# State space stage: decay differences of eight heads in one vector instruction, a clamp on ScalarE, and the causal mask moved into the C.B block

## The chip, the cores and the metric

The kernel runs on one core of one Trainium2 chip. The metric is the device time of one execution in microseconds (us); lower is better. Three runs of the kernel before gave 2155.07, 2155.57 and 2157.61 us, so the median is 2155.57 us.

## The reference, cut to what matters

The program is one layer of a streaming encoder: a gated feed-forward block, a token mixer with three kinds of heads, an output projection and a second feed-forward block, over 1024 prompt tokens and 64 sample tokens (1088 in all, width 1024). The change touches only the state space heads of the mixer (eight heads of 64 channels, two B/C groups of 128 states). Within a block of tokens they compute, for query position l and key position s,

```
acum  = cumsum(dt * A)                                  # decreasing along the tokens
cb    = einsum('bclgn,bcsgn->bclsg', Cm, Bm)            # one block per group, shared by 4 heads
seg   = acum[l] - acum[s]
decay = where(s <= l, exp(seg), 0)                      # one block per head
y_intra = einsum('bclsh,bcsh,bcshp->bclhp', cb * decay, dt, x)
```

and add the part that comes from the state carried over from earlier blocks. `cb` belongs to a group, `decay` to a head; the causal condition is the same for all heads.

## The kernel before, in words

The state space stage works on nine tiles of tokens, `TILES`: eight of 128 and one of 64. Each engine runs its own program in order, and semaphores order them against each other. All data is float32.

For tile j, **TensorE** (`ssd_pe`, `front`) broadcasts `acum` of each head over the partitions into two PSUM banks (eight pairs of products, L1720), transposes B, two small columns (`tk`: acum and dt of the tile's tokens) and x (L1726 to L1731). `back(j)` then forms the part from the carried state (L1765), the new state (L1771) and the part inside the tile (L1778); `cb(j+1)` forms the two C.B blocks in PSUM bank 4 (L1739); every second tile from the third on there are sums of squares for a norm (L1750). `front(j+1)` is ahead of `back(j)` in TensorE's program.

**VectorE** (`ssd_dve`) runs, for each tile j, `decays(j)`, `state(j-1)`, `operands(j)`:

- `decays`: copies `tk` out of PSUM (L1900), makes `de` (L1902), then eight instructions, one for each head, that read 128x128 differences from PSUM, subtract the head's column of `tk` and add the mask `msl` (0 where causal, -1e30 elsewhere) into `seg` (L1904);
- `state`: decays the carried state (L1913, both inputs in SBUF), adds the new part (L1917, one input in PSUM), and forms `yt` (L1924, four instructions, an input in PSUM);
- `operands`: x times dt (L1935), `de` times dt (L1938, both inputs in SBUF, eight columns), x times that (L1939), then two instructions of four heads each that multiply `seg` by the C.B block, which they read from PSUM (L1944).

**ScalarE** (`ssd_act`): exponentials of `de` (L1818), of the broadcast `acum` into `ea` (L1822), of `seg` in place (L1825), a copy of B (L1827); in some tiles squares (L1804), a logarithm and an exponential for the norm (L1811, L1814), and one cast of a finished mixer tile (L1834, tiles 2 to 5). A set of activation tables is loaded once at the start of the stage (L1798).

**GpSimd** (`ssd_pool`), in the loop over j: `carried(j+1)`, which multiplies C by `ea` in two instructions (L1965) as soon as `ea` of tile j+1 is there; the gate `z` times `yt` of tile j (L1983); for j = 4, 6 and 8 a norm over 256 tokens (L1975); for j = 2 to 5 the low part of a finished mixer tile (L1989). All of these read and write SBUF. So while VectorE is in tile J, GpSimd does `carried(J)` and then the rest of index j = J-1.

`M.dve(...)` records an instruction on a chain of VectorE and makes the engine wait for its end before the next one; `K.act(...)` does the same on ScalarE. `scratch` is a buffer of 1820 columns, of which this stage uses 0 to 1535 (`ysq`, `yrms`).

After the stage TensorE makes the output projection (`out_pe`) and then the second feed-forward block.

Of the kernel before, what the change touches and what calls it, by code (L numbers as in the profile page):

```python
# [23 lines left out]
ALU = mybir.AluOpType  # L24
ACT = mybir.ActivationFunctionType
# [4 lines left out]
P = 128  # L30
# [11 lines left out]
BIG = 1e30  # L42
LOG_EXP = "natural_log_exp_and_others"

SSD_H, SSD_P, SSD_N = 8, 64, 128
# [68 lines left out]
C_ID, C_B64, C_MSL, C_MQK, C_GM, C_BM, C_SEL, C_ONE = 0, 128, 256, 384, 512, 640, 896, 1920  # L114
# [8 lines left out]
def wait(e, sem, value):  # L123

    if value > 0:
        e.wait_ge(sem, value)
# [1572 lines left out]
def y_after(j, lag):  # L1699

    c, odd = divmod(j - lag - 1, 2)
    return c if not odd and 0 <= c < NYP - 2 else None
# [93 lines left out]
def ssd_act(K, e, M):  # L1796
    nc = K.nc
    nc.scalar.preload_act_table_set(LOG_EXP)  # L1798

    def square(c):  # L1800
        a, b = Y_PIECES[c]
        e.wait_ge(M.y2, min(2 * c + 2, NTT))
        wait(e, M.yss, c)
        nc.scalar.activation(K.ysq[:, :, :b - a], K.z[:, :, a:b], ACT.Square).then_inc(M.ysq, 1)  # L1804

    def rms(c):

        w = Y_PIECES[c][1] - Y_PIECES[c][0]
        e.wait_ge(M.yss, c + 1)
        wait(e, M.ynorm, c)  # L1810
        nc.scalar.activation(K.yrms[:, :, :w], K.ps[:, 7].rearrange("p (g q) -> p g q", g=2)[:, :, :w], ACT.Ln,  # L1811
                             bias=K.eps[:, 0:1], scale=1.0 / 256).then_inc(M.yln, 1)
        e.wait_ge(M.yln, c + 1)
        nc.scalar.activation(K.yrms[:, :, :w], K.yrms[:, :, :w], ACT.Exp, scale=-0.5).then_inc(M.yrs, 1)  # L1814

    for j, (a, r) in enumerate(TILES):
        e.wait_ge(M.de0, j + 1)
        nc.scalar.activation(K.de[:r, 0:8], K.de[:r, 0:8], ACT.Exp).then_inc(M.de1, 1)  # L1818
        e.wait_ge(M.seg, j + 1)
        wait(e, M.cea, j - 1)  # L1820
        wait(e, M.hupd, j - 1)
        nc.scalar.activation(K.ea[:, j % 2, :, :r],  # L1822
                             K.psf[:, :1024].rearrange("p (h q) -> p h q", h=SSD_H)[:, :, :r],
                             ACT.Exp).then_inc(M.ea, 1)
        nc.scalar.activation(K.seg[:r, j % 2, :, :r], K.seg[:r, j % 2, :, :r], ACT.Exp).then_inc(M.eseg, 1)  # L1825
        wait(e, M.hst_mm, j)
        nc.scalar.copy(K.btok[:r, :], K.ps[:r, 3, 0:256]).then_inc(M.b_read, 1)  # L1827
        if y_after(j, 2) is not None:
            square(y_after(j, 2))
        if y_after(j, 3) is not None:  # L1830
            rms(y_after(j, 3))
        if j >= 2 and j - 2 < len(MIX_EARLY):
            k = MIX_EARLY[j - 2]
            nc.scalar.copy(K.nh[:, k], mixed_tile(K, k)).then_inc(M.mhi_early, 1)  # L1834
    square(NYP - 2)
    e.wait_ge(M.h_read, NTT)
    e.wait_ge(M.y_mm, NTT)
    e.wait_ge(M.hupd, NTT)
    e.wait_ge(M.hst_mm, NTT)
    ssd_hi(K, e, M, 0)  # L1840
    rms(NYP - 2)
    square(NYP - 1)
    ssd_hi(K, e, M, 1)
    rms(NYP - 1)
    ssd_hi(K, e, M, 2)
# [39 lines left out]
def ssd_dve(K, e, M):  # L1885
    nc = K.nc
    V = nc.vector
    e.wait_ge(M.xc, 16)
    e.wait_ge(M.proj_mm, IN_START[IN_STEPS])
    V.memset(K.H[:], 0.0).then_inc(M.H, 1)  # L1890
    pa = K.psf[:, :1024].rearrange("p (h q) -> p h q", h=SSD_H)
    heads = lambda t, r: t[:r].rearrange("p (h q) -> p h q", h=SSD_H)
    hv = K.H[:].rearrange("p (h q) -> p h q", h=SSD_H)

    def decays(j):
        a, r = TILES[j]
        e.wait_ge(M.a_mm, j + 1)
        e.wait_ge(M.b_mm, j + 1)

        V.tensor_copy(K.tk[:r, :], K.ps[:r, 3, 256:272]).then_inc(M.sm_read, 1)  # L1900
        e.wait_ge(M.sm_read, j + 1)
        V.tensor_tensor(K.de[:r, 0:8], pa[:r, :, r - 1], K.tk[:r, 0:8], ALU.subtract).then_inc(M.de0, 1)  # L1902
        for h in range(SSD_H):
            ins = V.scalar_tensor_tensor(out=K.seg[:r, j % 2, h, :r], in0=pa[:r, h, :r], scalar=K.tk[:r, h:h + 1],  # L1904
                                         in1=K.msl[:r, :r], op0=ALU.subtract, op1=ALU.add)
        ins.then_inc(M.seg, 1)

    def state(j):

        a, r = TILES[j]  # L1910
        e.wait_ge(M.h_read, j + 1)
        dst = K.Hp if j == TP // P - 1 else K.H
        V.tensor_tensor(K.ht[:].rearrange("p (h q) -> p h q", h=SSD_H), hv,  # L1913
                        K.ea[:, j % 2, :, r - 1:r].to_broadcast([P, SSD_H, SSD_P]), ALU.mult).then_inc(M.hupd, 1)
        e.wait_ge(M.hupd, j + 1)
        e.wait_ge(M.hst_mm, j + 1)
        V.tensor_tensor(dst[:], K.ht[:], K.ps[:, 6], ALU.add).then_inc(M.hst_read, 1)  # L1917
        if j == TP // P - 1:
            e.wait_ge(M.cache, 16 * (5 + GLA_H))
            V.tensor_copy(K.H[:], K.Hin).then_inc(M.H, 1)  # L1920
        e.wait_ge(M.y_mm, j + 1)
        wait(e, M.y2, j)
        for u in range(4):
            ins = V.scalar_tensor_tensor(out=K.yt[:, u, :r], in0=K.xc[:, u, a:a + r],  # L1924
                                         scalar=K.vec[:, V_D + u:V_D + u + 1], in1=K.ps[:, 5, P * u:P * u + r],
                                         op0=ALU.mult, op1=ALU.add)
        ins.then_inc(M.y1, 1)

    def operands(j):

        a, r = TILES[j]
        e.wait_ge(M.x_mm, j + 1)
        wait(e, M.hst_read, j)
        px = K.ps[:r, 2].rearrange("p (h q) -> p h q", h=SSD_H)
        V.tensor_tensor(heads(K.xdt, r), px, K.tk[:r, 8:16].rearrange("p (h o) -> p h o", o=1)  # L1935
                        .to_broadcast([r, SSD_H, SSD_P]), ALU.mult).then_inc(M.xdt, 1)
        e.wait_ge(M.de1, j + 1)
        M.dve(V.tensor_tensor(K.de[:r, 8:16], K.de[:r, 0:8], K.tk[:r, 8:16], ALU.mult))  # L1938
        V.tensor_tensor(heads(K.xde, r), px, K.de[:r, 8:16].rearrange("p (h o) -> p h o", o=1)  # L1939
                        .to_broadcast([r, SSD_H, SSD_P]), ALU.mult).then_inc(M.x_read, 1)  # L1940
        e.wait_ge(M.eseg, j + 1)
        e.wait_ge(M.cb2_mm, j + 1)
        for u in range(2):
            ins = V.tensor_tensor(K.seg[:r, j % 2, 4 * u:4 * u + 4, :r], K.seg[:r, j % 2, 4 * u:4 * u + 4, :r],  # L1944
                                  K.ps[:r, 4, P * u:P * u + r].rearrange("p (o q) -> p o q", o=1)
                                  .to_broadcast([r, 4, r]), ALU.mult)
        ins.then_inc(M.m, 1)

    for j in range(NTT):
        decays(j)  # L1950
        if j:
            state(j - 1)
        operands(j)
    state(NTT - 1)
# [45 lines left out]
def mixed_tile(K, k):  # L2000
    return K.z[:, k] if k < 4 else K.gg[:, k - 4] if k < 6 else K.fq[:, k - 6]
# [291 lines left out]
def hybrid_layer(nc, i, o):  # L2293
    with ExitStack() as ctx:
        K = Core()
        K.nc, K.second = nc, second

        def at(name, col, shape, dt=F32):
            return nc.alloc_sbuf_tensor_at("sb_" + name, [P] + shape, dt, offset=SB0 + 4 * col)
# [10 lines left out]
        c = K.const  # L2310
# [51 lines left out]
        scratch = at("scratch", 29856, [5 * W])  # L2362
# [2 lines left out]
        K.lnv = scratch[:, 4 * W:]  # L2365
        K.qz = scratch[:, :2 * P].rearrange("p (s n) -> p s n", s=2)
        K.ysq = scratch[:, :1024].rearrange("p (t n) -> p t n", t=4)
        K.yrms = scratch[:, 1024:1536].rearrange("p (g n) -> p g n", g=2)
        K.whi, K.wlo = at("whi", 31680, [2, STEP], F32R), at("wlo", 35776, [2, STEP], F32R)
        K.wraw_mix = at("wraw", 39872, [STEP])  # L2370
# [17 lines left out]
        u = U0 + 5 * T  # L2388
# [20 lines left out]
        M = MixSems(sem, "mix_")  # L2409
# [213 lines left out]
def shape_constants():  # L2623

    c = np.zeros((P, NCONST), np.float32)
    r = np.arange(P)
    c[:, C_ID:C_ID + P] = np.eye(P)
    c[:, C_ONE:C_ONE + P] = 1.0
    c[:, C_B64:C_B64 + P] = r[:, None] // 64 == r[None] // 64
    c[:, C_MQK:C_MQK + P] = np.where(r[None] <= r[:, None], 0.0, -BIG)  # L2630
    c[:, C_MSL:C_MSL + P] = np.where(r[:, None] <= r[None], 0.0, -BIG)
    c[:, C_GM:C_GM + P] = (r[:, None] <= r[None]) & (r[:, None] // GLA_L == r[None] // GLA_L)
    c[:, C_BM:C_BM + 256] = r[:, None] // GLA_K == np.arange(256)[None] // GLA_V
    for h in range(SSD_H):
        c[SMALL_DT + h, C_SEL + h * P:C_SEL + (h + 1) * P] = 1.0
    for h in range(FOX_H):
        c[SMALL_FF + h, C_SEL + h * P:C_SEL + (h + 1) * P] = -8.0
    return c
# [107 lines left out]
```

## Time and profile before

| | us |
|---|---|
| median of three runs | 2155.57 |
| the profiled execution | 2153.6 |
| its span, first to last instruction | 2151.8 |
| state space stage in it, first product to first product of the output projection | 1236.4 to 1318.8 |

The span is the time between the first and the last instruction on the core; the rest of the profiled execution's time, 1.8 us, lies around it. All positions given later are us from the start of the span. An instruction's row gives its start, its length, and in brackets how long its engine had been idle before it and what ended that. Lengths of neighbouring instructions of one engine overlap a little, because the next one starts before the last one's results have landed; the distance from start to start is called its step below.

### The profile page before, as it was taken

What the parts mean: (1) busy time and instruction counts of PE and PEld (TensorE: products, weight loads), DVE (VectorE), ACT (ScalarE), POOL (GpSimd) and SP (SyncE); (2) the same over time, 40 slices, a digit from 0 to 9 for tenths busy, and PEclk for the clock granted to TensorE, in tenths of its full rate; (3) what the DMA queues carried; (4) which work ended last, traced back from release to release, by engine and by line L of the source; (5) the groups of instructions that cost most, each with busy time, mean ns of one, the idle gap of its engine ahead of it and who ended that gap; (6) DMA issues with size and microseconds to landing.
All of it is one profiled execution on the core that took longest, in us unless ns stands there. A gap on an engine that the chain in (4) does not pass through costs nothing.

```text
span 2151.8 us, 36157 instructions
## 1 busy us (share of the span) xinstructions
PE 2065.5 (96%) x15199; PEld 1984.3 (92%) x15199; DVE 1254.3 (58%) x1808; ACT 772.7 (36%) x1215; POOL 268.4 (12%) x333
## 2 busy tenths in 40 slices
PE   6899999999999989999999988988999999999999
PEld 6899999999999979668889977988999999999999
DVE  6755655556766554455555196257555556566764
ACT  4433333334333343553242243233333333333331
POOL 2000000000000430231221054200000000000000
PEclk9999999999999989999999999999999999999999
DMA  4222222236865331101011102312223222368664
GB/s 144 76 81 96 107 96 83 96 122 252 349 244 203 137 144 57 43 1 40 21 41 40 41 5 113 122 41 76 81 96 118 90 96 87 145 250 335 233 218 161
DMA packets 56289, 257.24 MB, mean 120 GB/s; under 512 B 6280, under 2 KB 10728, under 8 KB 46784
## 3 DMA queue, kind: packets, MB, share of 16 engines
q1 hardware_dynamic: 41888, 194.44, 24.7%
q0 software_dynamic: 14240, 60.49, 7.2%
q8 instruction: 121, 1.98, 0.4%
q14 instruction: 40, 0.33, 0.0%
HBM read 195.78 MB, written 59.12 MB: 118 GB/s over the span
## 4 chain that ended last, share of the span: by engine, by line
PE 76%; issue 11%; DVE 8%; DMA 2%; ACT 2%; POOL 1%; SPq 0%; ACTq 0%; DVEq 0%; POOLq 0%
PE ps L167 68%; PE ps L1220 2%; PE ps L1259 2%; PE ps L1232 1%; DVE sb_nrm L304 1%; POOL sb_rms L187 1%; DMA sb_h_raw<-h_kept 1%; DVE sb_x L411 1%; DVE sb_xl L452 1%; DVE sb_seg L1904 1%; DMA sb_down_raw<-wb 1%; DVE sb_xl L400 1%; DVE sb_x L438 1%; DVE sb_h_lo L885 1%; DMA sb_h_first_raw<-h_kept 1%
## 5 line engine op out<-in xcount | busy, mean ns | idle before, releaser
L167 PE MATMUL ps<-sb_xh,sb_up_hi 128*128 128x272 f32 x2480 | 719.8, 290 | 34.4 <-ACT sb_u L560 15.1
L167 PE MATMUL ps<-sb_xl,sb_up_hi 128*128 128x272 f32 x2480 | 719.2, 290 | 0.0
L167 PE MATMUL ps<-sb_xh,sb_up_lo 128*128 128x272 f32 x2480 | 716.8, 289 | 0.0
L167 PEld LDWEIGHTS ps<-sb_xh,sb_up_hi 128*128 128x128 f32 x2480 | 472.2, 190 | 37.8 <-issue 25.1
L167 PEld LDWEIGHTS ps<-sb_xh,sb_up_lo 128*128 128x128 f32 x2480 | 471.6, 190 | 0.0
L167 PEld LDWEIGHTS ps<-sb_xl,sb_up_hi 128*128 128x128 f32 x2480 | 471.3, 190 | 0.0
L167 PE MATMUL ps<-sb_h_hi,sb_down_hi 128*128 128x272 f32 x1188 | 342.2, 288 | 3.0 <-DVE sb_down_lo L830 3.0
L167 PE MATMUL ps<-sb_h_hi,sb_down_lo 128*128 128x272 f32 x1188 | 343.5, 289 | 0.0
L167 PE MATMUL ps<-sb_h_lo,sb_down_hi 128*128 128x272 f32 x1188 | 341.4, 287 | 0.0
L167 PE MATMUL ps<-sb_nh,sb_whi 128*128 128x362 f32 (+1 forms) x696 | 232.4, 334 | 6.3 <-ACT sb_fq L1067 4.4
L167 PE MATMUL ps<-sb_nl,sb_whi 128*128 128x362 f32 (+1 forms) x696 | 230.6, 331 | 0.0
L167 PE MATMUL ps<-sb_nh,sb_wlo 128*128 128x362 f32 (+1 forms) x696 | 230.3, 331 | 0.0
L167 PEld LDWEIGHTS ps<-sb_h_hi,sb_down_hi 128*128 128x128 f32 x1188 | 223.4, 188 | 3.7 <-DVE sb_down_lo L830 3.7
L167 PEld LDWEIGHTS ps<-sb_h_lo,sb_down_hi 128*128 128x128 f32 x1188 | 223.8, 188 | 0.0
L167 PEld LDWEIGHTS ps<-sb_h_hi,sb_down_lo 128*128 128x128 f32 x1188 | 223.2, 188 | 0.0
L351 ACT CAST sb_up_hi<-sb_up_sum 128x512 fp32r<-128x512 f32 x168 | 104.2, 621 | 253.8 <-PE ps L167 239.9
L357 DVE TENSOR_TENSOR sb_up_lo<-sb_up_raw,sb_up_hi 128x512 fp32r<-128x512 f32 x134 | 92.2, 692 | 130.7 <-ACT sb_up_hi L351 130.7
L824 ACT CAST sb_down_hi<-sb_down_raw 128x1408 fp32r<-128x1408 f32 x54 | 74.2, 1375 | 261.0 <-PE ps L167 213.9
L167 PEld LDWEIGHTS ps<-sb_nh,sb_whi 128*128 128x128 f32 x696 | 132.7, 191 | 10.2 <-ACT sb_fq L1067 4.7
L934 DVE SCALAR_TENSOR_TENSOR sb_x<-ps,sb_x 128x544 f32<-128x544 f32 x96 | 65.4, 720 | 129.2 <-PE ps L167 126.6
L357 DVE TENSOR_TENSOR sb_up_lo<-sb_up_sum,sb_up_hi 128x512 fp32r<-128x512 f32 x168 | 114.0, 689 | 34.0 <-ACT sb_up_hi L351 33.9
L167 PEld LDWEIGHTS ps<-sb_nl,sb_whi 128*128 128x128 f32 x696 | 132.7, 191 | 0.1
(296 smaller groups left out, 2793.8 us busy)
## 6 DMA issues: line engine op xcount, KB each, us to landing
sb_down_raw<-wb SPq DMA_DIRECT2D x92, 704.0 KB, 5.3
sb_up_raw<-wa SPq DMA_DIRECT2D x44, 1024.0 KB, 4.8
sb_h_raw<-h_kept SPq DMA_DIRECT2D x60, 544.0 KB, 6.2
sb_wraw<-wm SPq DMA_DIRECT2D x17, 1024.0 KB, 4.8
h_kept<-sb_hs_b POOLq DMA_DIRECT2D x20, 816.0 KB, 4.8
h_kept<-sb_hbuf POOLq DMA_DIRECT2D x42, 272.0 KB, 2.3
h_kept<-sb_hs_a POOLq DMA_DIRECT2D x20, 544.0 KB, 3.2
sb_h_first_raw<-h_kept SPq DMA_DIRECT2D x10, 544.0 KB, 4.7
```

Source lines behind the costliest of these rows:

```text
L167: mm = K.nc.tensor.matmul(out, a, b, start=first and n == 0, stop=last and n == 2, skip_group_check=loose)
L187: K.nc.gpsimd.tensor_tensor(K.rms[:, a:b], K.rms[:, a:b], K.sqs[:, (o - NPC) % 2, :b - a], ALU.add).then_inc(N.f.added, 1)
L304: K.nc.vector.scalar_tensor_tensor(out=K.nrm[:, n % 4, :b - a], in0=K.x[:, k, a:b], scalar=K.vec[:, gain + k:gain + k + 1], in1=K.rms[:, a ...
L351: K.nc.scalar.copy(K.ahi[:, n % RING], up_weight(K, n)).then_inc(N.f.ahi, 1)
L357: K.nc.vector.tensor_tensor(K.alo[:, n % RING], up_weight(K, n), K.ahi[:, n % RING].bitcast(F32), ALU.subtract).then_inc(N.f.alo, 1)
L400: K.nc.vector.tensor_tensor(K.xl[:, q, kk], K.x[:, k, cols], K.xh[:, q, kk].bitcast(F32), ALU.subtract).then_inc(N.f.xlo, 1)
L411: K.nc.vector.scalar_tensor_tensor(out=K.x[:, k, cols], in0=K.x[:, k, cols], scalar=K.vec[:, gain + k:gain + k + 1], in1=K.rms[:, cols], o ...
L438: K.nc.vector.tensor_tensor(out, a, b, ALU.subtract).then_inc(N.f.xsum, 1)
L824: K.nc.scalar.copy(down_slot(K, g)[0][:], down_raw(K, g, 0)).then_inc(N.f.bhi, 1)
L934: K.nc.vector.scalar_tensor_tensor(out=x, in0=bank2(K, 2 * (g % 4)), scalar=0.5 * sign, in1=x, op0=ALU.mult, op1=ALU.add).then_inc(N.f.x_u ...
L1220: mm = nc.tensor.matmul(K.psf[:r, 1024 * (u % 2) + k:1024 * (u % 2) + k + n], q, rhs, start=True, stop=True)
L1259: mm = nc.tensor.matmul(K.ps[o:o + 64, 6 + u % 2, :r], v, K.pt[:w, u % 2, i, :r], start=i == 0, stop=i == len(tiles) - 1)
```

## The change

The eight `decays` instructions of a tile become one that covers all heads, subtracts the other way round (`tk` minus the broadcast, so causal entries are positive) and adds no mask. ScalarE clamps the result at zero (Relu, chained by `K.act`) and takes the exponential with scale -1. The constant `msl` becomes 1 where causal and 0 elsewhere. In `operands` a new chained instruction multiplies the two C.B blocks by `msl` and puts them into SBUF (`cbm`, columns 1536 to 1791 of `scratch`); the two multiplications of `seg` read `cbm` in place of PSUM. The wait for the C.B block comes ahead of the wait for the exponential.

```diff
-        nc.scalar.activation(K.seg[:r, j % 2, :, :r], K.seg[:r, j % 2, :, :r], ACT.Exp).then_inc(M.eseg, 1)
+        K.act(nc.scalar.activation(K.seg[:r, j % 2, :, :r], K.seg[:r, j % 2, :, :r], ACT.Relu))
+        nc.scalar.activation(K.seg[:r, j % 2, :, :r], K.seg[:r, j % 2, :, :r], ACT.Exp, scale=-1.0).then_inc(M.eseg, 1)
@@ decays
-        for h in range(SSD_H):
-            ins = V.scalar_tensor_tensor(out=K.seg[:r, j % 2, h, :r], in0=pa[:r, h, :r], scalar=K.tk[:r, h:h + 1],
-                                         in1=K.msl[:r, :r], op0=ALU.subtract, op1=ALU.add)
-        ins.then_inc(M.seg, 1)
+        V.tensor_tensor(K.seg[:r, j % 2, :, :r], K.tk[:r, 0:8].rearrange("p (h o) -> p h o", o=1)
+                        .to_broadcast([r, SSD_H, r]), pa[:r, :, :r], ALU.subtract).then_inc(M.seg, 1)
@@ operands
+        e.wait_ge(M.cb2_mm, j + 1)
+        M.dve(V.tensor_tensor(K.cbm[:r, :, :r], K.ps[:r, 4, :2 * P].rearrange("p (u q) -> p u q", u=2)[:, :, :r],
+                              K.msl[:r, :r].rearrange("p (o q) -> p o q", o=1).to_broadcast([r, 2, r]), ALU.mult))
         e.wait_ge(M.eseg, j + 1)
-        e.wait_ge(M.cb2_mm, j + 1)
         for u in range(2):
             ins = V.tensor_tensor(K.seg[:r, j % 2, 4 * u:4 * u + 4, :r], K.seg[:r, j % 2, 4 * u:4 * u + 4, :r],
-                                  K.ps[:r, 4, P * u:P * u + r].rearrange("p (o q) -> p o q", o=1)
-                                  .to_broadcast([r, 4, r]), ALU.mult)
+                                  K.cbm[:r, u, :r].rearrange("p (o q) -> p o q", o=1).to_broadcast([r, 4, r]),
+                                  ALU.mult)
@@ buffers and constants
+        K.cbm = scratch[:, 1536:1536 + 2 * P].rearrange("p (u q) -> p u q", u=2)
-    c[:, C_MSL:C_MSL + P] = np.where(r[:, None] <= r[None], 0.0, -BIG)
+    c[:, C_MSL:C_MSL + P] = r[:, None] <= r[None]
```

## Rows read from the trace of the kernel before

**Rows 1.** The chain that ended last, from 1319 us: start, length, what.

```profile
1319.04 97.63 PE ps L167 x576
```

**Rows 2.** Busy time of the engines in the state space stage.

```profile
core 0: us, PE busy (x) PEld busy (x) DVE busy (x) ACT busy (x) POOL busy (x), PEclk, DMA share, GB/s
1236.00:1316.00 80.00, 67.95 (x608) 55.79 (x608) 72.99 (x193) 36.90 (x57) 50.41 (x36) 0.98 0.04 11
```

**Rows 3.** VectorE's waits for other engines, 1250 to 1310: total, times, longest.

```profile
DVE sb_H L1917 <- PE ps L1771: 0.3, 1, 0.3
DVE sb_yt L1924 <- PE ps L1778: 0.3, 1, 0.3
```

**Rows 4.** Timeline of VectorE in tile 3: start, length, instruction.

```profile
1261.88 0.17 DVE L1900 COPY sb_tk<-ps 128x16 f32<-128x16 f32 x1
...
1262.16 2.15 DVE L1904 SCALAR_TENSOR_TENSOR sb_seg<-ps,sb_tk,sb_const 128x128 f32<-128x128 f32 x8
1264.23 0.68 DVE L1913 TENSOR_TENSOR sb_ht<-sb_H,sb_ea 128x512 f32<-128x512 f32 x1
...
1267.18 0.81 DVE L1938 TENSOR_TENSOR sb_de<-sb_de,sb_tk 128x8 f32<-128x8 f32 x1
1268.03 0.69 DVE L1939 TENSOR_TENSOR sb_xde<-ps,sb_de 128x512 f32<-128x512 f32 x1
1268.64 1.27 DVE L1944 TENSOR_TENSOR sb_seg<-sb_seg,ps 128x512 f32<-128x512 f32 x2
1269.83 0.17 DVE L1900 COPY sb_tk<-ps 128x16 f32<-128x16 f32 x1
```

**Rows 5.** The lines with like instructions elsewhere: length min/median/max in ns, place.

```profile
L158 DVE TENSOR_TENSOR sb_wlo<-sb_wraw,sb_whi x34: 1218/1221/1995, 745.8 to 1372.8; 128x1024 fp32r<-128x1024 f32 x34
L1647 DVE TENSOR_TENSOR sb_gd<-ps,sb_const x17: 404/424/425, 1055.9 to 1080.6; 128x256 f32<-128x256 f32 x17
```

**Rows 6.** Timeline of VectorE, last tile: the eight instructions.

```profile
1302.89 1.61 DVE L1904 SCALAR_TENSOR_TENSOR sb_seg<-ps,sb_tk,sb_const 64x64 f32<-64x64 f32 x8
```

**Rows 7.** Timeline of GpSimd while VectorE is in tiles 3 to 7.

```profile
1265.44 2.53 POOL L1965 TENSOR_TENSOR sb_cea<-sb_xc,sb_ea 128x512 f32<-128x512 f32 x2 [4.20 <-ACT sb_ea L1822]
1267.91 1.28 POOL L1983 TENSOR_TENSOR sb_z<-sb_z,sb_yt 128x512 f32<-128x512 f32 x1
1269.14 2.51 POOL L1989 TENSOR_TENSOR sb_nl<-sb_fq,sb_nh 128x1088 fp32r<-128x1088 f32 x1
...
1285.04 2.37 POOL L1975 TENSOR_TENSOR sb_z<-sb_z,sb_scratch 128x1024 f32<-128x1024 f32 x1
1287.36 2.50 POOL L1989 TENSOR_TENSOR sb_nl<-sb_gg,sb_nh 128x1088 fp32r<-128x1088 f32 x1
1289.83 2.96 POOL L1965 TENSOR_TENSOR sb_cea<-sb_xc,sb_ea 128x512 f32<-128x512 f32 x2
```

**Rows 8.** Timeline of VectorE beside the two long GpSimd instructions of tile 6.

```profile
1285.99 2.15 DVE L1904 SCALAR_TENSOR_TENSOR sb_seg<-ps,sb_tk,sb_const 128x128 f32<-128x128 f32 x8
1288.06 2.35 DVE L1913 TENSOR_TENSOR sb_ht<-sb_H,sb_ea 128x512 f32<-128x512 f32 x1
```

**Rows 9.** Timelines of VectorE and GpSimd in the norm ahead of the mixer.

```profile
757.06 1.10 DVE L304 SCALAR_TENSOR_TENSOR sb_nrm<-sb_x,sb_vec,sb_rms 128x364 f32<-128x364 f32 x2 [3.67 <-ACT sb_rms L204]
758.67 1.81 DVE L304 SCALAR_TENSOR_TENSOR sb_nrm<-sb_x,sb_vec,sb_rms 128x364 f32<-128x364 f32 x2
758.77 1.31 POOL L290 TENSOR_TENSOR sb_nl<-sb_nrm,sb_nh 128x364 fp32r<-128x364 f32 x1 [2.12 <-ACT sb_nh L281]
```

**Rows 10.** All of those VectorE instructions, grouped by line: busy, mean ns | idle before.

```profile
L304 DVE SCALAR_TENSOR_TENSOR sb_nrm<-sb_x,sb_vec,sb_rms 128x362 f32<-128x362 f32 (+1 forms) x24 | 20.5, 896 | 3.7 <-ACT sb_rms L204 3.7
```

**Rows 11.** Timeline of ScalarE in tile 3, and the stage's one table load.

```profile
1264.34 1.02 ACT L1822 ACTIVATE sb_ea<-ps 128x1024 f32<-128x1024 f32 x1 [1.86 <-DVE sb_seg L1904]
1265.27 1.05 ACT L1825 ACTIVATE sb_seg<-sb_seg 128x1024 f32<-128x1024 f32 x1
...
L1798 ACT ACT_TABLE_LOAD  x1: 1283/1283/1283, 1236.1 to 1236.1; - x1
```

## The prediction

> **What bounds the kernel now.** First I asked which engine the time hangs on outside the changed stage. After it the chain of waits is TensorE without a gap for almost 100 us [rows 1], and nothing in that part waits for a VectorE or GpSimd instruction of the state space stage other than through the stage's end. So whatever the stage gains or loses is kept one for one, and only the stage has to be read.
>
> Inside the stage TensorE is busy 68 of 80 us, VectorE 73, ScalarE 37 and GpSimd 50 [rows 2]. The 73 contain the start and the end of the stage; between 1250 and 1310 us VectorE waits for another engine's result for 0.6 us in all [rows 3]. It is the bound, and a tile lasts as long as VectorE's program for it: 1269.83 - 1261.88 = 7.95 us in tile 3 [rows 4]. The reader is to see one thing more in those rows. L1938 handles eight columns and takes 0.81 us. It ends when GpSimd's pair L1965 ends, 1265.44 + 2.53 = 1267.97 [rows 4, 7]. That time is a wait, though no list of waits has it.
>
> **The change part by part.** All sums are against the profiled execution (2153.6 us, span 2151.8); it is 2.0 us below the median, so the difference found is added to 2155.57.
>
> *Eight instructions become one.* From the first of the eight to the next instruction it is 1264.23 - 1262.16 = 2.07 us [rows 4]. No row has one 128x1024 subtraction with one input in PSUM and a broadcast column; nearest are 1.22 us for a 128x1024 operation on SBUF [rows 5] and the eight as they are, 2.15 us. I take 1.22, because the 128x512 pairs with one input in PSUM (L1939, L1944) last 0.64 to 0.69 each [rows 4], the rate of [rows 5]. Neighbours overlap: two L1944 of some 0.68 end after 1.27, so 0.09 is shared, and the step is 1.13. Saved: 0.94 in each of eight tiles. In the last tile the eight last 1.61 [rows 6], a step of 1.52, and one instruction of 512 elements has a step of 0.59, which saves 0.93. Together -8.5 us.
>
> *The C.B block is masked into SBUF.* A 128x256 product of PSUM and a constant takes 0.42 us [rows 5]. It is chained: the chained L1938 ends at 1267.99 and L1939 starts at 1268.03 [rows 4], so the overlap of 0.09 is lost and 0.04 is added. Against a step of 0.33 that makes 0.45 in each of eight tiles and some 0.3 in the last: +3.9 us. Queued behind this new wait are the two multiplications, then the next tile's copy of `tk`. The C.B wait that is moved ahead of the exponential's costs nothing: TensorE forms that block right behind the products for which L1924 of the same tile waits, and three more instructions stand between L1924 and the mask. Without that cover VectorE would wait here for TensorE directly, which it does for 0.6 us in 60 now [rows 3].
>
> Alone, these two parts give -8.5 + 3.9 = -4.6 us.
>
> *The rule that every instruction empties the pipe.* The rows above show neighbours overlapping by 0.09 us. The Trainium skill, "VectorE: DVE Perf Modes", section "The DRAIN you can't avoid", says that the next instruction does not start until the last one has left the pipe, and that a semaphore between two costs nothing extra. By that the eight would cost their full lengths (8 x 0.34 = 2.7), the chained mask no more than 0.42, and the two parts together would give -9.9 instead of -4.6. The trace does not bear it out: eight instructions of 0.34 us end after 2.15 [rows 4].
>
> *The multiplications of `seg` get both inputs from SBUF.* This is the part that decides. L1913 has both inputs in SBUF; beside an idle GpSimd it takes 0.68 us [rows 4], but in tile 6 it takes 2.35, from 1288.06 to 1290.41, while GpSimd's L1989 runs to 1289.86 [rows 7, 8]. It sat out the other engine's whole instruction and needed 0.55 more. The GpSimd pair behind it took 2.96 instead of 2.53 [rows 7]: it waited in turn. In the same stretch the eight L1904, with an input in PSUM, kept 2.15 us beside L1975 and L1989 [rows 7, 8], and L1944 kept 1.27 beside L1983 and L1989 [rows 4, 7]. So a VectorE instruction with two SBUF inputs and a GpSimd instruction exclude each other, and one with an input in PSUM does not care. The change moves L1944 from the second kind to the first.
>
> Where does it land? In tile 3 everything up to the mask comes 0.94 earlier, GpSimd's work too, since it hangs on `ea`, which hangs on `seg`. L1983 then ends 1269.19 - 0.94 = 1268.25. The first multiplication is asked for at 1268.64 - 0.94 + 0.45 = 1268.15, waits 0.1, and loses nothing of note (0.55 after the release against a step of 0.59). But at 1268.25 GpSimd asks for L1989 too, ahead of the second multiplication, which only comes up when the first is through. Who wins is shown by the norm ahead of the mixer: two L304 back to back take 1.10 us, and 1.81 when one L290 of GpSimd, asked for 0.1 us after the first started, falls between them [rows 9]. Over all 24 L304 the mean is 0.90 against 0.59 for one that does not wait [rows 9, 10]: nearly every second one is held up. So L1989 goes in, and the second multiplication waits 2.51 - 0.04 = 2.47 us, on the engine that bounds the stage.
>
> L1989 follows L1983 in tiles 3, 4 and 6, L1975 (2.37, wait 2.33) in tiles 5 and 7 [rows 7]; two more L1989 and one more L1975 have the same lengths. Tiles 1, 2 and 8 have neither. That is 3 x 2.47 + 2 x 2.33 = +12.1 us. One wait becomes shorter: the L1989 behind tile 5's L1975 now starts when tile 5's second multiplication is through, so L1913 of tile 6, 0.28 + 1.13 = 1.41 after the tile's start, waits 2.47 - 1.41 = 1.06 instead of 2.35 - 0.68 = 1.67: -0.6.
>
> *The clamp on ScalarE.* It adds 1.05 us, the length of L1825 on the same tile, and a chained gap [rows 11]. Then `ea` (step 0.93), Relu (1.05 + 0.04) and the exponential (1.05) end 3.1 us after `seg`. VectorE needs the result after L1913, L1917, L1924, L1935, L1938, L1939 and the mask, 1268.64 - 1264.23 + 0.45 = 4.9 us after `seg` [rows 4]. Cover 1.8 us: nothing. If ScalarE came late by more than that, every microsecond would land on VectorE.
>
> **The sum** is -4.6 + 12.1 - 0.6 = +6.9 us: 2153.6 becomes 2160.5, and the median 2155.57 becomes **2162.5**. Late next is nothing: TensorE, with 68 us of work in 80 [rows 2], gets `seg` 2.5 us later in five tiles, but the L1924 that uses its products stands behind the same wait on VectorE.
>
> **The rivals.** (a) *The pair keeps its place.* If the second multiplication follows the first without GpSimd getting in between, nothing is paid but 0.1 us a tile; GpSimd's long instruction starts 1.1 us later. In tile 6 that hurts: L1913 comes up 1.1 + 1.4 = 2.5 after L1983's end, L1989 ends 1.1 + 2.33 + 2.47 = 5.9 after it, a wait of 3.4 against 1.7 now. Then -4.6 + 0.5 + 1.7 = -2.4: 2153.2. For it: VectorE's queue is full at that moment. Against it: [rows 9]. It decides from the point where a second instruction issued back to back wins over one that waits. That the broadcast input doesn't count as an SBUF input gives -4.6, 2151.0; against it, L1913 has a broadcast input too.
>
> (b) *The single instruction is no faster than the eight*, because a column repeated 128 times or two PSUM banks slow it. Then 8.5 us are not saved: +15.4, 2171. Against it: L1939 has a broadcast column and PSUM and takes 0.69 for 512, and L1822 reads the same two banks in 1.02 us [rows 4, 11].
>
> (c) *Relu needs another set of tables.* The stage has one load, 1.28 us [rows 11]. Two more in each tile would lengthen the 3.1 us after `seg` to 5.7, 0.8 more than the cover of 4.9 allows, in nine tiles: +7, so 2169.5. The Trainium skill, "ScalarE: Activation LUTs", section "Table sets: the hidden batching unit", says that relu is in every set, by which no load is added; no row here has a Relu.
>
> **How the numbers follow.** The forecast has 0.76, (a) 0.15, (b) 0.04, (c) 0.05. Within the forecast the wait of each of five tiles may be off by 0.3, the mask by 0.1 in nine tiles, L1938 of a tile may just miss its place ahead of L1983 (+1.2), and TensorE, which idles longer, may be granted less than the 0.98 of [rows 2] (no row prices that; 1 us is allowed for it): 2158.0 to 2167.5. That holds 8 in 10 with a part of the others between. About 4.3 us (0.2%) is what a measurement of this kernel can tell from no change: slower 0.82, within 0.13 (most of (a)), faster 0.05.
>
> **What would show it right or wrong.** Right: one DVE instruction of about 1.22 us at the decays; a mask of 0.42; the two multiplications of `seg` no longer 1.27 in a pair but some 3.7 in tiles 3 to 7, ending 0.55 after a GpSimd instruction's end, and about 1.3 in tiles 1, 2 and 8; tile lengths near 7.4 and 9.9 instead of 7.95; no new wait for ScalarE. Wrong: the pair at 1.27 everywhere (rival a), an instruction over 2 us at the decays (b), table loads between the activations (c), or VectorE waiting for `seg` from ScalarE.

## The result and the profile after

The changed kernel takes 2160.49 us (median of 12 runs, 2157.84 to 2166.11) against 2155.43 for the kernel before in 12 runs of the same session: ratio 1.0026, interval 1.0018 to 1.0035. It is slower, by 5.1 us. Forecast were 2162.5 us, with a range of 2158.0 to 2167.5, and slower as the likeliest sign. The profiled execution has a span of 2157.5 us, 5.7 more than before.

First comes the row that answers to [rows 1], from the chain of waits of the kernel after (start, length, what). TensorE's gapless stretch begins 6.2 us later than before.

```profile
1325.28 98.09 PE ps L167 x576
```

The busy time of the engines in the stage, as in [rows 2]:

```profile
core 0: us, PE busy (x) PEld busy (x) DVE busy (x) ACT busy (x) POOL busy (x), PEclk, DMA share, GB/s
1236.00:1322.00 86.00, 71.55 (x608) 57.26 (x608) 79.11 (x139) 45.92 (x66) 53.13 (x36) 0.95 0.04 10
```

Six microseconds have been added to the stage and about the same to VectorE's busy time (72.99 in [rows 2]), although VectorE has 54 instructions fewer. So some of its instructions became longer. The timeline of VectorE in tile 3, which answers to [rows 4], and of the later instruction that answers to [rows 8], shows which (start, length, instruction):

```profile
1259.30 1.29 DVE L1945 TENSOR_TENSOR sb_seg<-sb_seg,sb_scratch 128x512 f32<-128x512 f32 x2
1260.52 0.17 DVE L1901 COPY sb_tk<-ps 128x16 f32<-128x16 f32 x1
...
1260.80 1.21 DVE L1904 TENSOR_TENSOR sb_seg<-sb_tk,ps 128x1024 f32<-128x1024 f32 x1
1261.93 0.68 DVE L1912 TENSOR_TENSOR sb_ht<-sb_H,sb_ea 128x512 f32<-128x512 f32 x1
...
1264.88 0.80 DVE L1937 TENSOR_TENSOR sb_de<-sb_de,sb_tk 128x8 f32<-128x8 f32 x1
1265.72 0.69 DVE L1938 TENSOR_TENSOR sb_xde<-ps,sb_de 128x512 f32<-128x512 f32 x1
1266.33 0.41 DVE L1941 TENSOR_TENSOR sb_scratch<-ps,sb_const 128x256 f32<-128x256 f32 x1
1266.77 3.58 DVE L1945 TENSOR_TENSOR sb_seg<-sb_seg,sb_scratch 128x512 f32<-128x512 f32 x2
1270.28 0.16 DVE L1901 COPY sb_tk<-ps 128x16 f32<-128x16 f32 x1
...
1291.08 1.58 DVE L1912 TENSOR_TENSOR sb_ht<-sb_H,sb_ea 128x512 f32<-128x512 f32 x1
```

The difference takes 1.21 us where the eight took 2.15, and the next instruction starts 1.13 after it. The mask takes 0.41 and starts the pair 0.44 later. The pair, L1945, takes 1.29 in tile 2 and 3.58 in tile 3. GpSimd's timeline beside it, which answers to [rows 7]:

```profile
1265.62 1.28 POOL L1984 TENSOR_TENSOR sb_z<-sb_z,sb_yt 128x512 f32<-128x512 f32 x1
1266.86 2.94 POOL L1990 TENSOR_TENSOR sb_nl<-sb_fq,sb_nh 128x1088 fp32r<-128x1088 f32 x1
...
1286.37 2.83 POOL L1976 TENSOR_TENSOR sb_z<-sb_z,sb_scratch 128x1024 f32<-128x1024 f32 x1
```

L1984 ends at 1266.90, 0.13 after the pair was asked for. L1990, asked for at 1266.86, takes 2.94 instead of 2.51: it waited 0.43 for the first multiplication. It ends at 1269.80, and the pair ends at 1270.35, 0.55 later. The two engines took turns: L1984, first multiplication, L1990, second multiplication. The pairs of tiles 3 to 7 take 3.58, 3.59, 3.45, 3.58 and 3.45 us, 11.2 more than five of 1.28 together.

VectorE's waits, 1236 to 1322 (total, times, longest), and ScalarE in tile 3, which answers to [rows 11]:

```profile
DVE sb_seg L1945 <- ACT sb_seg L1826: 1.5, 1, 1.5
DVE sb_yt L1923 <- PE ps L1778: 0.4, 2, 0.3
```

```profile
1262.04 1.03 ACT L1822 ACTIVATE sb_ea<-ps 128x1024 f32<-128x1024 f32 x1 [0.92 <-DVE sb_seg L1904]
1262.96 1.05 ACT L1825 ACTIVATE sb_seg<-sb_seg 128x1024 f32<-128x1024 f32 x1
1264.05 1.06 ACT L1826 ACTIVATE sb_seg<-sb_seg 128x1024 f32<-128x1024 f32 x1
```

No load of a table stands between `ea`, the clamp (L1825) and the exponential (L1826). The exponential ends at 1265.11 and is wanted at 1266.77: 1.66 us of cover. One wait for it is longer than before: 1.5 us in tile 0, where the kernel before waited 0.64.

The length of each tile, from its copy of `tk` to the next one's, and of the tail from tile 8's copy to the output projection's first product; the stage goes from the first L1720 to that product (all in us, worked out from the timelines of one profiled execution each; e1 to e8 are the experiments below):

| kernel | 0 | 1 | 2 | 3 | 4 | 5 | 6 | 7 | tail | stage |
|---|---|---|---|---|---|---|---|---|---|---|
| before | 6.95 | 7.98 | 7.95 | 7.95 | 7.93 | 7.94 | 8.98 | 7.94 | 16.18 | 82.36 |
| after | 6.22 | 7.47 | 7.47 | 9.76 | 9.77 | 9.63 | 10.01 | 9.61 | 15.74 | 88.24 |
| e1 block stays in PSUM | 6.81 | 8.71 | 7.47 | 7.47 | 7.47 | 7.47 | 8.97 | 7.47 | 16.17 | 80.56 |
| e2 before, block copied | 7.55 | 8.41 | 8.42 | 10.71 | 10.70 | 10.57 | 10.71 | 10.56 | 17.01 | 97.19 |
| e3 GpSimd behind the pair | 6.81 | 8.72 | 7.52 | 7.51 | 7.93 | 7.93 | 8.87 | 8.95 | 18.10 | 84.90 |
| e4 eight differences | 6.50 | 9.15 | 7.92 | 7.92 | 7.91 | 7.93 | 8.97 | 7.91 | 16.30 | 83.07 |
| e5 two clamps | 6.99 | 8.71 | 7.48 | 7.47 | 7.57 | 8.72 | 7.74 | 7.47 | 16.17 | 80.88 |
| e6 three clamps | 8.08 | 9.79 | 8.07 | 9.88 | 8.07 | 8.07 | 8.40 | 8.07 | 16.15 | 87.14 |
| e7 small product early | 6.81 | 7.54 | 6.71 | 6.71 | 7.30 | 7.49 | 9.94 | 6.71 | 15.32 | 77.07 |
| e8 long ones spread | 5.90 | 7.31 | 6.70 | 7.30 | 6.94 | 7.54 | 7.31 | 7.54 | 15.29 | 74.38 |

Tiles 1 and 2 become half a microsecond shorter, tiles 3, 4, 5 and 7 become 1.7 to 1.8 longer: the saving and the loss stand in different tiles of the same run.

### The profile page after: what moved, and what is told of

Its sections match the earlier page's. It is cut to its first block, busy times and chain, and to the rows that moved or that the text cites. A ratio compares the mean times of both kernels' runs of the same rounds, so it can differ in the third digit from the quotient of the medians.

```text
span 2157.5 us, 36112 instructions
## 1 busy us (share of the span) xinstructions
PE 2068.5 (96%) x15199; PEld 1984.9 (92%) x15199; DVE 1260.0 (58%) x1754; ACT 781.9 (36%) x1224; POOL 270.9 (13%) x333
## 3 DMA queue, kind: packets, MB, share of 16 engines
q8 instruction: 121, 1.98, 0.4%
## 4 chain that ended last, share of the span: by engine, by line
PE 75%; issue 11%; DVE 8%; DMA 2%; ACT 2%; POOL 1%; SPq 0%; ACTq 0%; DVEq 0%; POOLq 0%
PE ps L167 67%; PE ps L1220 2%; PE ps L1259 2%; PE ps L1232 1%; DVE sb_nrm L304 1%; DVE sb_seg L1945 1%; POOL sb_rms L187 1%; DVE sb_x L411 1%; DVE sb_xl L452 1%; DVE sb_h_lo L885 1%; DVE sb_xl L400 1%; DMA sb_down_raw<-wb 1%; DVE sb_x L438 1%; DMA sb_h_first_raw<-h_kept 1%; DMA sb_h_raw<-h_kept 0%
## 5 line engine op out<-in xcount | busy, mean ns | idle before, releaser
L167 PE MATMUL ps<-sb_xh,sb_up_hi 128*128 128x272 f32 x2480 | 720.0, 290 | 33.0 <-ACT sb_u L560 13.7
```

The lines of the kernel that those rows point to most:

```text
L167: mm = K.nc.tensor.matmul(out, a, b, start=first and n == 0, stop=last and n == 2, skip_group_check=loose)
```

## The experiments

The theory: the two multiplications, now with both inputs in SBUF, and GpSimd's instructions exclude each other, and GpSimd's long one gets in between the two. Rivals for where the time went: the clamp on ScalarE, the masking step itself, or a difference that saves less than thought. The first four runs share a chip and 27 runs of the kernel before (2155.6 us), the last four another chip and 27 runs (2155.99).

### The masked block written back to PSUM

```diff
-        M.dve(V.tensor_tensor(K.cbm[...], K.ps[:r, 4, ...], K.msl[...], ALU.mult))
+        cbp = K.ps[:r, 4, :2 * P].rearrange("p (u q) -> p u q", u=2)[:, :, :r]
+        M.dve(V.tensor_tensor(cbp, cbp, K.msl[...], ALU.mult))
...
-                                  K.cbm[:r, u, :r]...
+                                  K.ps[:r, 4, P * u:P * u + r]...
```

> The changed kernel with one difference: the masked C.B block is written back into its own PSUM bank in place of SBUF, so that the two multiplications of seg again have one input in PSUM. All lengths and waits of the change stay. Theory of exclusion (a VectorE instruction with two SBUF inputs and a GpSimd instruction keep each other out): the pair goes back from 3.45 to 3.6 us to 1.27 in tiles 3 to 7, those tiles from 9.6 to 10.0 us to about 7.45 (tile 6 somewhat longer, since L1912 still waits there for GpSimd), and the kernel is about 4 us below the kernel before: 2150.5 to 2152.5. Rival (the loss comes from the chained mask and the later exponential, and the multiplications only show it): the tiles stay near 9.7 and the time near 2160.

Measured: 2153.36 us (2148.79 to 2155.98, 11 runs), ratio 0.9989, interval 0.998 to 0.9998. VectorE by line in the stage (busy, mean ns of one | idle before), and its timeline in tile 6:

```profile
L1946 DVE TENSOR_TENSOR sb_seg<-sb_seg,ps 128x512 f32<-128x512 f32 x16 | 10.3, 685 | 1.7 <-ACT sb_seg L1826 1.5
L1942 DVE TENSOR_TENSOR ps<-ps,sb_const 128x256 f32<-128x256 f32 x8 | 3.4, 422 | 0.0
```

```profile
1287.14 2.83 DVE L1912 TENSOR_TENSOR sb_ht<-sb_H,sb_ea 128x512 f32<-128x512 f32 x1
```

Only the place of a 128x256 block differs from the change, the instructions are the same, and the kernel is 7.1 us faster than the change. The sixteen multiplications have a mean of 685 ns, and each pair takes 1.28 us; in the change the mean is 1406:

```profile
L1945 DVE TENSOR_TENSOR sb_seg<-sb_seg,sb_scratch 128x512 f32<-128x512 f32 x16 | 21.8, 1406 | 1.7 <-ACT sb_seg L1826 1.5
```

So the loss is the second input in SBUF. The rest of the change is a small gain, as the first two parts of the sum said: 7.47 instead of 7.95 in an undisturbed tile. It is less than expected for two reasons. Tiles 0 and 1 are longer here than in the change (15.5 against 13.7), at a lower TensorE clock (last section). And tile 6 and the tail gain nothing against the kernel before: L1912 of tile 6 pays 2.83 against 2.35 [rows 8], because VectorE comes to it earlier while L1991 still runs, and in the tail L1912 and the copy L1919 take 0.23 and 0.45 longer beside GpSimd's L1967.

### The kernel before, with the block copied to SBUF

```diff
+        M.dve(V.tensor_copy(K.cbm[:r, :, :r], K.ps[:r, 4, :2 * P]...))
         e.wait_ge(M.eseg, j + 1)
...
-                                  K.ps[:r, 4, P * u:P * u + r]...
+                                  K.cbm[:r, u, :r]...
```

> The kernel before (eight differences with the mask added, no clamp), with one addition: the C.B block is copied from PSUM into SBUF by one chained VectorE instruction, and the two multiplications read the copy. So the exclusion is put into the old kernel by itself. Theory of exclusion: 0.45 us for the copy in nine tiles (+4), the second multiplication waits some 2.3 us in tiles 3 to 7 (+11.6), and L1913 in tile 6 some 0.6 less: +15, near 2170. Rival (only the added instruction costs): +4, near 2159.5, pairs at 1.27 to 1.3.

Measured: 2171.32 us (2168.09 to 2172.72, 4 runs), ratio 1.0073, interval 1.0058 to 1.0088. VectorE's timeline in tiles 2 and 3:

```profile
1265.29 1.29 DVE L1945 TENSOR_TENSOR sb_seg<-sb_seg,sb_scratch 128x512 f32<-128x512 f32 x2
...
1266.79 2.15 DVE L1904 SCALAR_TENSOR_TENSOR sb_seg<-ps,sb_tk,sb_const 128x128 f32<-128x128 f32 x8
...
1273.26 0.41 DVE L1942 COPY sb_scratch<-ps 128x256 f32<-128x256 f32 x1
1273.71 3.59 DVE L1945 TENSOR_TENSOR sb_seg<-sb_seg,sb_scratch 128x512 f32<-128x512 f32 x2
```

Here the eight differences, the mask and ScalarE's work are those of before; the loss appears all the same, in the same tiles and with the same 3.59 us (and once more in tile 0, where the pair meets GpSimd's L1966 and takes 2.53). A tile goes from 7.95 to 8.42 where no long GpSimd instruction stands (the chained step on 128x256, 0.46) and to 10.7 where one does (2.3 more). The exclusion needs nothing else of the change.

### GpSimd's long instruction held back until the pair is through

```diff
         G.tensor_tensor(K.z[...], K.z[...], K.yt[:, :, :r], ALU.mult).then_inc(M.y2, 1)
+        if j + 1 < NTT:
+            e.wait_ge(M.m, j + 2)
         if y_after(j, 3) is not None:
```

> The changed kernel, with GpSimd's long instructions (the norm and the low part of a mixer tile) held back by one more wait until the pair of multiplications of the tile that VectorE is in has ended. VectorE's own program is untouched. Theory of exclusion: the pairs go to about 1.29 in all tiles, but the long instructions now run into the next tile's L1912, which comes 1.4 us after the tile's start and waits about 1 us in tiles 4, 5, 7 and 8, and in tile 6 GpSimd falls behind by a second long instruction: the sum is about +0.5 against the kernel before, 2154.5 to 2157.5. Rival (the loss has nothing to do with GpSimd): near 2160 or above, because GpSimd only starts later.

Measured: 2156.27 us (2154.24 to 2160.69, 10 runs), ratio 1.0006, interval 0.9997 to 1.0015. VectorE and GpSimd around tiles 5 and 6:

```profile
1284.35 1.79 DVE L1912 TENSOR_TENSOR sb_ht<-sb_H,sb_ea 128x512 f32<-128x512 f32 x1
...
1289.66 1.29 DVE L1945 TENSOR_TENSOR sb_seg<-sb_seg,sb_scratch 128x512 f32<-128x512 f32 x2
...
1292.28 1.66 DVE L1912 TENSOR_TENSOR sb_ht<-sb_H,sb_ea 128x512 f32<-128x512 f32 x1
...
1297.46 2.36 DVE L1945 TENSOR_TENSOR sb_seg<-sb_seg,sb_scratch 128x512 f32<-128x512 f32 x2
...
1301.15 2.81 DVE L1912 TENSOR_TENSOR sb_ht<-sb_H,sb_ea 128x512 f32<-128x512 f32 x1
```

```profile
1283.10 2.49 POOL L1992 TENSOR_TENSOR sb_nl<-sb_fq,sb_nh 128x1088 fp32r<-128x1088 f32 x1 [1.27 <-DVE sb_seg L1945]
...
1296.27 3.00 POOL L1966 TENSOR_TENSOR sb_cea<-sb_xc,sb_ea 128x512 f32<-128x512 f32 x2
```

Nothing of VectorE's work is changed against the change, only when GpSimd may ask; four of the five long pairs are back at 1.29, and 4.2 us of the median come back. About half of the loss returns at the next place with two SBUF inputs: L1912 takes 1.79, 1.79, 1.66 and 2.81 in tiles 4 to 7, and 2.20 in tile 8. In tile 6 the pair meets the two halves of L1966 and alternates with them: 2.36 us, ending 0.55 after L1966. This is rival (a) made true by a wait, at 2156.3 instead of the 2153.2 that (a) gave: (a) charged a later collision in tile 6 alone, and L1912 collided in five tiles. The profile is that of the longest of the ten runs, and its stage starts 5 us later than the change's; only its lengths inside the stage are compared here.

### Eight differences, but of the two-input kind

e4 is e1 with the one difference cut into eight again.

```diff
-        V.tensor_tensor(K.seg[:r, j % 2, :, :r], K.tk[:r, 0:8]..., pa[:r, :, :r], ALU.subtract)
+        for h in range(SSD_H):
+            ins = V.tensor_tensor(K.seg[:r, j % 2, h, :r], K.tk[:r, h:h + 1].to_broadcast([r, r]),
+                                  pa[:r, h, :r], ALU.subtract)
```

> The kernel of e1 with the one difference instruction of a tile made eight again, one for each head, without a mask (clamp, chained mask in PSUM and scaled exponential as in e1). If the single instruction is worth 0.94 us a tile on the engine that bounds the stage, this loses 8 to 8.5 us against e1: near 2159.5, that is the kernel before plus 0.45 us for the mask in nine tiles. If TensorE had bounded the stage in e1, part of it would not show and the time would lie between, 2153 to 2157.

Measured: 2154.14 us (2152.73 to 2156.54, 10 runs), ratio 0.9997, interval 0.9988 to 1.0006. This expectation missed. VectorE in one tile, and the line's mean beside the one of the kernel with three operands (e2):

```profile
1272.52 1.66 DVE L1905 TENSOR_TENSOR sb_seg<-sb_tk,ps 128x128 f32<-128x128 f32 x8
```

```profile
L1905 DVE TENSOR_TENSOR sb_seg<-sb_tk,ps 128x128 f32<-128x128 f32 x64 | 13.3, 279 | 0.0
```

```profile
L1904 DVE SCALAR_TENSOR_TENSOR sb_seg<-ps,sb_tk,sb_const 128x128 f32<-128x128 f32 x64 | 17.2, 341 | 0.0
```

The eight without the mask operand take 1.66 us, not 2.15. Of the 0.94 us that the change takes from a tile's differences, 0.49 comes from the form with two operands in place of three (2.15 to 1.66) and 0.45 from making one instruction of eight (7.92 to 7.47 in the table). The form with three also does a second operation, the addition of the mask; which of the two costs the 0.49 is not shown. In the profiled executions e4 is 2.5 us behind e1 in the stage; the medians are 0.8 apart with overlapping ranges, so the runs alone don't separate the two.

### A second and a third clamp

e5 and e6 are e1 with one and with two more Relu of the same tile behind the first.

```diff
         K.act(nc.scalar.activation(K.seg[...], K.seg[...], ACT.Relu))
+        K.act(nc.scalar.activation(K.seg[...], K.seg[...], ACT.Relu))
```

> The kernel of e1 with the clamp on ScalarE made twice (1.08 us more ahead of the exponential in every tile; the second clamp changes no value). Theory (the clamp lies beside VectorE's work; in the changed kernel the exponential ends some 1.6 us ahead of its use): only tile 0, which has no cover, gets 1 us longer; time within about 1 us of e1, 2153 to 2155. Rival (ScalarE is as late as VectorE, and the clamp costs what it lasts): 1.08 in nine tiles, +9.7, near 2163.

> The kernel of e1 with the clamp made three times (2.16 us more). If the cover is 1.6 us, some 0.5 us shows in each of tiles 1 to 7 and 2.2 in tile 0: 5 to 6 us above e1, 2157.5 to 2160. If ScalarE has more room than that: as e1. If it has none: +19.

Measured: two clamps 2152.28 us (2150.12 to 2155.81, 10 runs), ratio 0.9987, interval 0.9978 to 0.9996, no slower than e1; three clamps 2158.36 us (2156.16 to 2159.98, 10 runs), ratio 1.0011, interval 1.0002 to 1.002. VectorE's waits in the stage with two, then with three:

```profile
DVE sb_seg L1947 <- ACT sb_seg L1827: 2.5, 1, 2.5
```

```profile
DVE sb_seg L1948 <- ACT sb_seg L1828: 6.1, 5, 3.6
DVE sb_ht L1914 <- PE ps L1765: 2.4, 3, 1.3
```

```profile
1284.54 1.28 DVE L1948 TENSOR_TENSOR sb_seg<-sb_seg,ps 128x512 f32<-128x512 f32 x2 [0.63 <-ACT sb_seg L1828]
```

A clamp's step is 1.09 us (1262.96 to 1264.05 above). One more fits into the cover of 1.66; two more are 2.18 and stick out by 0.5, and tiles 2, 4, 5 and 7 wait 0.60 to 0.64 each. That is 2.5 of the 6.6 us by which the stage of the three clamps is longer than e1's. The rest lies in tiles 0, 1 and 3. In tiles 1 and 3 most of L1914's wait for TensorE falls (second row), and in tile 3 L1914 then also collides with GpSimd. The expectation met the total and not these places. So the one clamp of the change costs nothing where there is cover, and ScalarE is not where the change lost. With two clamps the exponential is late in tile 0 alone, by 2.5 us, and that tile is only 0.2 us longer than in e1: TensorE's products for tile 1 come late as well.

### Two rearrangements on top of e1

The first moves the small product of eight columns (0.80 us in most tiles, a wait) from behind `xdt` to a place behind `ht`, where GpSimd has no instruction yet.

```diff
 V.tensor_tensor(K.ht[...], hv, K.ea[...], ALU.mult).then_inc(M.hupd, 1)
+        if j + 1 < NTT:
+            small(j + 1)
...
-        e.wait_ge(M.de1, j + 1)
-        M.dve(V.tensor_tensor(K.de[:r, 8:16], K.de[:r, 0:8], K.tk[:r, 8:16], ALU.mult))
+        if j == 0:
+            small(j)
```

The second also gives GpSimd's four low-part instructions to tiles 1, 2, 3 and 5 of its loop instead of 2 to 5; 4 is the one where the norm (L1976) already stands ahead of it.

```diff
-        if j >= 2 and j - 2 < len(MIX_EARLY):
-            k = MIX_EARLY[j - 2]
+        if j in EARLY_AT:
+            k = MIX_EARLY[EARLY_AT.index(j)]
...
+EARLY_AT = (1, 2, 3, 5)
```

> The kernel of e1 with the eight-column product of de and dt (both inputs in SBUF) moved in VectorE's program from behind GpSimd's pair L1966 to right behind L1912, where GpSimd has nothing to do in most tiles. Theory of exclusion: the 0.80 us that this instruction takes is a wait of 0.65; in the new place it takes 0.15 and lies in a gap, so a tile of VectorE falls from 7.47 to about 6.75. TensorE needs 6.6 us a tile and 8.3 in each tile with sums, so only a part of the 7 x 0.7 shows: 2 to 4 us below e1. Rival (the 0.80 us is the price of this form of instruction): as e1.

> The kernel of e7 with the four low-part instructions of GpSimd in the indices 1, 2, 3 and 5 in place of 2, 3, 4 and 5, so that none follows a norm. Theory of exclusion: L1912 of tile 6, 2.8 us in e1, goes back to 0.7, and tile 6 loses up to 2 us unless TensorE's sums bound it: 1 to 2 us below e7. Rival: no change against e7.

Measured: 2149.45 us (2147.91 to 2152.95, 11 runs), ratio 0.9973, interval 0.9964 to 0.9982; and 2146.66 us (2145.57 to 2149.23, 5 runs), ratio 0.9962, interval 0.995 to 0.9975. VectorE in the first of them, tile 3 and tile 6, and then both lines in the second:

```profile
1265.09 0.16 DVE L1911 TENSOR_TENSOR sb_de<-sb_de,sb_tk 128x8 f32<-128x8 f32 x1
...
1285.97 2.84 DVE L1918 TENSOR_TENSOR sb_ht<-sb_H,sb_ea 128x512 f32<-128x512 f32 x1
1288.74 1.23 DVE L1911 TENSOR_TENSOR sb_de<-sb_de,sb_tk 128x8 f32<-128x8 f32 x1
```

```profile
1277.23 0.15 DVE L1911 TENSOR_TENSOR sb_de<-sb_de,sb_tk 128x8 f32<-128x8 f32 x1
...
1283.81 0.68 DVE L1918 TENSOR_TENSOR sb_ht<-sb_H,sb_ea 128x512 f32<-128x512 f32 x1
```

The same exclusion, read the other way round, is a gain: an eight-column instruction that took 0.80 takes 0.15 where the other engine is idle, and a tile falls to 6.71. In the first kernel tile 6 pays 2.84 and 1.23; in the second no tile is above 7.54. By the medians the second is 9.3 us faster than the kernel before on its chip, and it beats both kernels. About 1.1 us of the difference between the two profiles is in tiles 0 and 1, where TensorE's clock differs; in tiles 2 to 7 it is 1.5 us.

## Why the prediction was right

*What bounds the stage.* Right. The stage grew by 5.88 us, the start of TensorE's gapless stretch moved by 5.87 beside a stage that started 0.37 later, and behind it nothing was given back beyond 0.6 us.

*Eight instructions become one: -0.94 a tile.* Right in size (1.21 us, a step of 1.13). What the prediction put down to one cause are two, as e4 shows: half of it comes with the form of two operands, which adds no mask.

*The mask: +0.45.* Right: 0.41 us and a step of 0.44, and the two parts together make tiles 1 and 2 shorter by 0.51 and 0.48, where 0.49 was forecast. In tile 1 that is partly luck: a wait of 0.34 for TensorE fell away, and the small product took 0.27 more. e1, which has the two parts without the second SBUF input, shows -0.48 as well. By the rule that the prediction weighed (the Trainium skill, "VectorE: DVE Perf Modes", section "The DRAIN you can't avoid") it would have been -1.1 a tile; no tile shows that. The same section of the Trainium skill adds that an instruction that isn't held starts earlier. The overlap of 0.08 behind L1904 agrees with this (1.21 long, a step of 1.13).

*Both inputs in SBUF: +12.1, minus 0.6.* Right in cause, place and order: GpSimd's long instruction goes in between the two, in tiles 3 to 7 and in no other, and each pair ends 0.55 behind it. The size was too large by a small amount: 2.30 instead of 2.47 for a pair, 2.17 instead of 2.33, 11.2 in all instead of 12.1. The prediction let a multiplication that waited end 0.55 after its release only for the first of the pair; to the second it added the whole wait of 2.47. In the trace the second ends 0.55 after GpSimd's end too, where alone it takes 0.68: that is 0.13 of the 0.17. L1912 of tile 6 waits 0.77 less than before; 0.6 was forecast. The Trainium skill, "SBUF — State Buffer", section "Who interferes with whom", says that a VectorE instruction with two SBUF inputs contends with a GpSimd instruction that reads SBUF, and that the order of issue decides who is blocked. The trace agrees on the first with a mean of 1406 ns in the change against 685 in e1 for the same multiplication, and on the second with L1990, which is asked for at 1266.86, while the first multiplication runs, and goes in ahead of the second.

*The clamp: nothing.* Right where it was argued, with a cover of 1.66 us for 1.8 forecast, and no load of a table (rival c). It overlooked tile 0, which has no `ht`, `H` and `yt` between the difference and the pair: there VectorE waits 1.5 us for ScalarE, which was among the signs that would show the prediction wrong. The wait cost 0.7 us at most, since TensorE's products for tile 1 end at 1244.9 and the tile at 1245.6.

*The rivals.* (a), the pair that keeps its place, fell with the alternation of L1984, L1945, L1990 and L1945; (b), the single instruction as slow as the eight, with its 1.21 us; (c), loads of tables, with their absence.

*The sum.* Tile by tile it was forecast as -0.49 in three tiles, then +1.98, +1.98, +1.84, +1.38 and +1.84, and -0.63 in the tail. It came out as -0.73, -0.51, -0.48, +1.81, +1.84, +1.69, +1.03, +1.67 and -0.44: +5.9 against +6.9. Of the 1.0 the pairs' waits are 0.85 and L1912 of tile 6 is 0.2; tile 0 came out 0.24 shorter than forecast, at a higher clock of TensorE than before (luck: nothing in the prediction gave it), and the tail 0.2 longer. Medians of the same session differ by 5.1.

## What to carry to other kernels

Where VectorE bounds a stage and GpSimd works beside it, look for the VectorE instructions that read SBUF alone: moving one operand from PSUM to SBUF cost 7.1 us here with the same instructions, and moving an eight-column instruction to where GpSimd idles saved 0.76 a tile. Two such VectorE instructions back to back did not stay together here: a GpSimd instruction that waited came in between, and its length was paid as instruction length that no list of waits shows. When a merge also drops an operand, price the two apart.

## What the runs showed of the hardware

A difference of 128x128 with one input in PSUM takes 279 ns in the form with two tensor operands and 341 in the form that also adds a third from SBUF; for eight in a row 1.66 against 2.15 us. The prediction had not looked for that difference.

Two inputs in SBUF are not the whole condition. L1904 of the kernel before reads a column and the mask from SBUF and a third input from PSUM, and kept its 2.15 us beside GpSimd [rows 8]. And L1919, a copy whose only input lies in SBUF, takes 0.93 us in e1, where GpSimd's L1967 runs from 1303.83 to 1305.24 and the copy ends 0.28 after it; in e7, where GpSimd ends 0.03 after the copy's start, it takes 0.42.

At the start of the stage TensorE's granted clock differs between kernels whose work there is the same. The stretches 1240 to 1248 us of the kernel after, and then of e1 (busy time of TensorE, clock, DMA share, GB/s):

```profile
1240.00:1244.00 4.00, 2.27 (x19) 1.00 0.00 0
1244.00:1248.00 4.00, 3.77 (x37) 1.00 0.02 4
```

```profile
1240.00:1244.00 4.00, 2.27 (x18) 0.93 0.00 0
1244.00:1248.00 4.00, 4.00 (x27) 0.64 0.00 0
```

In e1 the clock falls to the lower level (1.2 GHz) for most of 1244 to 1248; the kernel after keeps the upper level (2.4 GHz). The stage of e1 starts 0.98 us later, so the two stretches are not quite the same part of it. Counted from the start of the stage, TensorE does the same in both: it makes the products of tile 0, is idle for 1.73 us, and starts L1720 of tile 1 after 5.22 us. These products then take 3.33 us in e1 and 2.02 in the kernel after, and tiles 0 and 1 together take 1.8 us more in e1. Of the other kernels that start them after 5.22 us, e3, e5 and e7 need 3.32 to 3.35 and e6 and e8 2.02. The kernel before, with 1.41 us of work in 1240 to 1244, has a clock of 0.58 in 1244 to 1248. What decides between the two levels here stays open; it means that a difference of under 2 us between two of these kernels says little of the part that was changed.
